# Thirteen norms of the residual stream: the token's factor multiplied in behind the products

## The edit

Thirteen norms of X become "late". H gets only the gain, by one DVE product with a scalar operand per tile, as soon as a part of X has been added. The products of H stand in PSUM without the token's factor, and whoever evicts a bank multiplies it in.

- DVE adds ACT's squares up into one tile (`late_norm`); TensorE sums that tile across the partitions behind the first bank of the projection (`late_sums`), once with the factors along the columns (256 columns) and twice with them along the partitions (one column each, for V and H_TOK). The sums, 258 columns, go through ACT's root and DVE's reciprocal (RSTD).
- Banks of q, k, r, the gates and the feed-forwards are now emptied by DVE (`scale_pair`, a product with RSTD); ACT's functions then read SBUF. V and h_tok are still emptied by ACT, with a scale per partition (`copy_scaled`). The router's logits are scaled on DVE, with the bias apart.
- The two double norms take one late norm with both gains multiplied (BOTH_GAINS) and a factor from two sums of squares; X itself is written later, from a sum of its own (`first_sums`, `first_root`, `first_norm`).
- The down products of the feed-forwards wait chunk by chunk for their own inputs (`acted`).
- In `memory` the sums of the memory's norm stand behind the second bank of the query projection (`between` 1) and no longer behind the first.
- Norms of other things (heads, the memory, the mixers' outputs) are unchanged.

The diff, cut to what touches the steps above:

```diff
+            def late_sums(name):
+
+                b = ring_bank((name, 0))
+                pe.wait_ge(sem("squares_summed"), LATE[name] + 1)
+                mm(PS[b][:, 0:T], ones, tile(SQ, 0), True, False, True)
+                for t in range(2):
+                    ins = mm(PS[b][:, T + t:T + t + 1], SQ[:, t * P:(t + 1) * P], ones[:, 0:1], False, True, True)
+                ins.then_inc(banks.filled[b], 1)
...
+            def acted(name):
+
+                return {c: lambda c=c: pe.wait_ge(sem(name), min(4 * c + 4, FT)) for c in range(-(-FT // 4))}
...
-                sums(f"{l}_n{nth}")
-                fm(name, tiles(H, 8), FT // 2, pairs=True, norm=f"{l}_n{nth}")
...
-                down(f"{name}_down", tiles(A, FT))
...
+                between = {0: lambda: late_sums(f"{l}_n{nth}")}
...
+                fm(name, tiles(H, 8), FT // 2, pairs=True, norm=f"{l}_n{nth}", between=between)
+                down(f"{name}_down", tiles(A, FT), before=acted(f"{name}_act"))
...
-                sums(qn)
-                fm(f"{name}_q", tiles(H, 8), q_chunks, norm=qn, between={0: lambda: sums(srcn)})
+                begin_norm(qn)
+                fm(f"{name}_q", tiles(H, 8), q_chunks, norm=qn, between={0: lambda: late_sums(qn), 1: lambda: sums(srcn)})
...
             for t in range(2):
                 for k in range(KT):
                     mm(PS[b][:, t * E:(t + 1) * E], h[k][:, t * P:(t + 1) * P], S("w_router", k * E, (k + 1) * E),
-                       k == 0, False)
-                ins = mm(PS[b][:, t * E:(t + 1) * E], ones[0:1, :], S("b_router")[0:1, :], False, True)
-            ins.then_inc(banks.filled[b], 1)
+                       k == 0, k == KT - 1)
+            mm(PS[b][:, 2 * E:3 * E], ones[0:1, :], S("b_router")[0:1, :], True, True).then_inc(banks.filled[b], 1)
+            late_sums("n_moe")
...
+            def late_root(name):
+
+                n = NORMS[name]
+                b = banks.wait_filled(act, (name, 0))
+                act.activation(RSTD[:, :], PS[b][:, 0:T + 2], ACT.Sqrt, bias=n["eps"],
+                               scale=n["inv"]).then_inc(banks.emptied[b], 1)
...
-                squares(f"{l}_n{nth}", before)
+                squares_only(f"{l}_n{nth}", before)
+                late_root(f"{l}_n{nth}")
...
+                    banks.wait_emptied(act, (name, j))
                     if j >= 2:
-                        banks.wait_emptied(act, (name, j - 2))
-                    act.activation(EX[:, (j % 2) * T:(j % 2 + 1) * T], PS[b][:, 0:T], ACT.Silu).then_inc(sem(f"{name}_silu"), 1)
+                        act.wait_ge(sem(f"{name}_act"), j - 1)
+                    act.activation(TR[:, (j % 2) * T:(j % 2 + 1) * T], EX[:, (j % 2) * 512:(j % 2) * 512 + T],
+                                   ACT.Silu).then_inc(sem(f"{name}_silu"), 1)
...
                 name = "mem2" if l == "b2" else f"{l}_mem"
-                squares(qn, before)
+                squares_only(qn, before)
+                late_root(qn)
                 squares_only(srcn, lambda eng, part: eng.wait_ge(sem(f"{name}_loaded"), 16))
...
+            for t in range(2):
+                for u in range(2):
+                    copy_scaled(("h_tok", t, u), H_TOK[:, t * D + u * 512:t * D + (u + 1) * 512], TOKEN_FACTOR[t])
             for t in range(2):
                 act.wait_ge(sem("router_max"), t + 1)
                 act.activation(GATE_EXP[:, t * E:(t + 1) * E], LOGIT[:, t * 36:t * 36 + E], ACT.Exp,
                                bias=ST[:, 20 + t:21 + t]).then_inc(sem("router_exp"), 1)
-            for t in range(2):
-                for u in range(2):
-                    copy(("h_tok", t, u), H_TOK[:, t * D + u * 512:t * D + (u + 1) * 512])
...
+            def late_norm(name, x_part):
+
+                n = NORMS[name]
+
+                def add_squares(part):
+                    dve.wait_ge(sem("norm_squares"), norm_number[name] + part + 1)
+                    if part:
+                        if "first" in n:
+                            dve.tensor_tensor(tile(R, 0, 2), tile(R, 0, 2), tile(R, 2 * part, 2), ALU.add)
+                        link(dve.tensor_tensor(tile(SQ, 0, 2), tile(SQ, 0, 2), tile(SQ, 2 * part, 2), ALU.add))
+
+                for part in range(4):
+                    x_part(part)
+                    for i in (2 * part, 2 * part + 1):
+                        ins = dve.tensor_scalar(tile(n["dst"], i), tile(n["src"], i), n["gain"](i), None, ALU.mult)
+                    ins.then_inc(sem("norm_results"), 1)
+                    if part:
+                        add_squares(part - 1)
+                add_squares(3)
+                if "first" in n:
+                    dve.tensor_tensor(tile(R, 0), tile(R, 0), tile(R, 1), ALU.add)
+                    link(dve.tensor_tensor(tile(SQ, 0), tile(SQ, 0), tile(SQ, 1), ALU.add))
+                    dve.scalar_tensor_tensor(out=tile(SQ, 0), in0=tile(R, 0), scalar=n["first"]["then"], in1=tile(SQ, 0),
+                                             op0=ALU.mult, op1=ALU.add).then_inc(sem("squares_summed"), 1)
+                else:
+                    dve.tensor_tensor(tile(SQ, 0), tile(SQ, 0), tile(SQ, 1), ALU.add).then_inc(sem("squares_summed"), 1)
+                banks.wait_emptied(dve, (name, 0))
+                dve.reciprocal(RSTD[:, :], RSTD[:, :]).then_inc(sem("factors"), 1)
+                dve.wait_ge(sem("factors"), LATE[name] + 1)
+
...
+            def scale_pair(key, dst, scale=None):
+
+                b = banks.wait_filled(dve, key)
+                halves = lambda ap: ap.rearrange("p (m t) -> p m t", m=2)
+                factor = FACTOR.unsqueeze(1).broadcast_to([P, 2, T])
+                if scale:
+                    ins = dve.scalar_tensor_tensor(out=halves(dst), in0=halves(PS[b][:, :]), scalar=scale, in1=factor,
+                                                   op0=ALU.mult, op1=ALU.mult)
+                else:
+                    ins = dve.tensor_tensor(halves(dst), halves(PS[b][:, :]), factor, ALU.mult)
+                ins.then_inc(banks.emptied[b], 1)
...
+                late_norm(f"{l}_n{nth}", x_part)
+                for j in range(FT + 1):
+                    if j == 5 and "first" in NORMS[f"{l}_n{nth}"]:
+                        first_norm(f"{l}_n{nth}")
+                    if j < FT:
+                        if j >= 2:
+                            dve.wait_ge(sem(f"{name}_act"), j - 1)
+                        scale_pair((name, j), EX[:, (j % 2) * 512:(j % 2) * 512 + 512])
+                    if j:
+                        dve.wait_ge(sem(f"{name}_silu"), j)
+                        at = (j - 1) % 2
+                        dve.tensor_tensor(tile(A, j - 1), TR[:, at * T:(at + 1) * T], EX[:, at * 512 + T:at * 512 + 2 * T],
+                                          ALU.mult).then_inc(sem(f"{name}_act"), 1)
...
-                norm_out(qn)
+                late_norm(qn, x_part)
+                scale_units(f"{name}_q", Q, range(2), None if kq else 1 / 16)
                 norm_out(srcn)
+                if not kq:
+                    scale_units(f"{name}_q", Q, range(2, 4), 1 / 16)
...
+
+            late_norm("n_ffn", x_added_part("w_out"))
+            for j in range(FT + 1):
+                if j < FT:
+                    if j >= 2:
+                        dve.wait_ge(sem("conv_act"), j - 1)
+                    scale_pair(("conv", j), SCALED[:, (j % 2) * 512:(j % 2) * 512 + 512])
+                if j:
+                    convolve(j - 1)
...
             for l in ("l0", "l1"):
-                swiglu(l, 1)
-                norm_out(f"{l}_nmix")
...
+                scale_units(f"{l}_q", Q, range(4))
+                scale_units(f"{l}_k", K, [0])
                 norm_out(f"{l}_nq")
+                scale_units(f"{l}_k", K, range(1, 4))
...
+                    scale_units("iq", R, [0])
                     norm_out("l0_nik")
+                    scale_units("iq", R, [1])
```

More of the change, by code:

```diff
@@ L1106, in link, with copy_scaled @@
                 act.wait_ge(sem("act_steps"), steps[0])
+            def copy_scaled(key, dst, factor):
+                b = banks.wait_filled(act, key)
+                act.activation(dst, PS[b][:, :], ACT.Identity, scale=factor).then_inc(banks.emptied[b], 1)
             def copy(key, dst, src=lambda b: PS[b][:, :], func=ACT.Copy, scale=1.0):
```

301 lines of the change are left out of this document (182 added, 119 removed).

## The computation

```python
def rmsnorm(x, g):
    xf = x.astype(jnp.float32)
    y = xf * lax.rsqrt(jnp.mean(xf * xf, axis=-1, keepdims=True) + EPS)
    return (y * g.astype(jnp.float32)).astype(x.dtype)

# first_block
h = rmsnorm(x, norm_mix);  proj = h @ w_in          # chunked GLA, block attention, gates
x = x + mixed @ w_out
h = rmsnorm(x, norm_ffn)
u = causal_dwconv(h @ w_up, conv_w, conv_b);  a, bval = jnp.split(u, 2, axis=-1)
x = x + (jax.nn.silu(a) * bval) @ w_down
x = rmsnorm(x, norm_final)
# second_block: x + mixer(rmsnorm_2(x)), x + memory attention(rmsnorm_2(x)),
#               x + 32 experts, 4 a token, behind a router (rmsnorm_2(x)); rmsnorm_2(x)
# third_block, two layers
h = h + 0.5 * swiglu(rmsnorm_3(h, g), wg, wu, wd)
h = h + mixer(rmsnorm_3(h, mix_g))                   # l0: index scores, sparse + difference attention
h = h + memory_xattn(rmsnorm_3(h, mg), rmsnorm_3(mem, sg), wq, wkv, qg, kg, wo)
h = h + 0.5 * swiglu(rmsnorm_3(h, g), wg, wu, wd)
```

## Where the time went without the edit

| | |
|---|---|
| median of 3 runs | 3430.02 us (3429.18 to 3434.62) |
| profiled execution, its own time | 3434.8 us |
| its span | 3432.7 us |
| mean granted clock of TensorE | 0.965 of full |
| PE busy | 3186.9 us, 93% |
| DVE busy | 667.4 us, 19% |
| ACT busy | 526.2 us, 15% |
| moved | 721.98 MB, 210 GB/s over the span |

### Profiler output for the unedited kernel

How to read it: one execution, slowest core, us unless ns; L and a number is a source line. 1 busy time by engine, 2 the same in 40 slices (tenths; PEclk the granted TensorE clock), 3 DMA queues, 4 the chain that set the end, 5 groups by cost and what they waited for, 6 DMA issues and landing times.

```text
span 3432.7 us, 34481 instructions
## 1 busy us (share of the span) xinstructions
PE 3186.9 (93%) x14366; PEld 2275.2 (66%) x14366; DVE 667.4 (19%) x1545; ACT 526.2 (15%) x1054; POOL 12.0 (0%) x20
## 2 busy tenths in 40 slices
PE   8999999889999999998987999979999999999998
PEld 5787888667734343433333888757688888766887
DVE  0121320231111111111111100353200100344100
ACT  1220210121111111111111000132200000232100
POOL 0000000000000000000000000000000000000000
PEclk9899999899899999999999999989999999999999
DMA  7242334214299999999998335312343444513341
GB/s 286 80 147 98 130 140 171 98 62 147 82 429 428 428 428 429 428 429 428 428 429 376 123 147 184 145 51 86 112 158 147 147 147 147 196 56 129 123 147 61
DMA packets 52073, 721.98 MB, mean 210 GB/s; under 512 B 5676, under 2 KB 5676, under 8 KB 8320
## 3 DMA queue, kind: packets, MB, share of 16 engines
q1 hardware_dynamic: 48672, 705.73, 51.6%
q0 software_dynamic: 3296, 14.69, 1.2%
HBM read 719.28 MB, written 1.12 MB: 210 GB/s over the span
## 4 chain that ended last, share of the span: by engine, by line
PE 73%; DMA 15%; DVE 5%; ACT 1%; issue 1%; SPq 0%; ACTq 0%; POOL 0%; DVEq 0%; POOLq 0%
PE ps L491 61%; DMA sb_a<-stream 8%; DMA sb_weights<-stream 7%; PE ps L944 5%; PE ps L966 4%; PE ps L886 2%; PE ps L921 2%; DVE sb_squares L1420 2%; PE ps L629 1%; DVE sb_h L1422 0%; DVE sb_softmax_stats L1454 0%; ACT sb_squares L1143 0%; DVE sb_k L1422 0%; DVE sb_a L1777 0%; ACT sb_squares L1150 0%
## 5 line engine op out<-in xcount | busy, mean ns | idle before, releaser
L491 PE MATMUL ps<-sb_h,sb_weights 128*128 128x256 f32 x5200 | 1152.4, 385 | 41.4 <-DVE sb_h L1422 40.4
L491 PEld LDWEIGHTS ps<-sb_h,sb_weights 128*128 128x128 f32 x5200 | 1003.6, 193 | 188.9 <-issue 44.5
L944 PE MATMUL ps<-sb_weights,sb_k 128*64 128x512 f32 x1792 | 461.8, 609 | 28.8 <-DMA sb_weights<-stream 25.4
L491 PE MATMUL ps<-sb_a,sb_weights 128*128 128x256 f32 x1888 | 412.2, 381 | 12.8 <-issue 5.1
L491 PEld LDWEIGHTS ps<-sb_a,sb_weights 128*128 128x128 f32 x1888 | 360.5, 191 | 64.5 <-issue 6.6
L944 PEld LDWEIGHTS ps<-sb_weights,sb_k 128*64 128x64 f32 x1792 | 143.9, 140 | 315.2 <-issue 280.5
L966 PE MATMUL ps<-sb_weights,sb_k 128*64 128x512 f32 x768 | 238.3, 616 | 52.0 <-DMA sb_a<-stream 29.0
L491 PE MATMUL ps<-sb_o,sb_weights 128*128 128x256 f32 x1024 | 225.1, 381 | 8.6 <-DVE sb_o L1422 4.2
L491 PEld LDWEIGHTS ps<-sb_o,sb_weights 128*128 128x128 f32 x1024 | 195.0, 191 | 37.2 <-issue 5.5
L966 PEld LDWEIGHTS ps<-sb_weights,sb_k 128*64 128x64 f32 x768 | 72.8, 141 | 194.3 <-issue 194.3
L1420 DVE RECIPROCAL sb_squares<-sb_squares 128x512 f32<-128x512 f32 (+1 forms) x49 | 130.5, 2664 | 309.7 <-ACT sb_squares L1143 309.7
(11 more groups left out here) (223 smaller groups left out, 1898.4 us busy)
## 6 DMA issues: line engine op xcount, KB each, us to landing
sb_weights<-stream SPq DMA_DIRECT2D x303, 2048.0 KB, 12.4
sb_a<-stream SPq DMA_DIRECT2D x32, 2048.0 KB, 18.3
sb_a<-tables POOLq DMA_DIRECT2D x2, 2048.0 KB, 16.2
sb_o<-mem POOLq DMA_DIRECT2D x3, 1024.0 KB, 10.1
sb_a<-tables POOLq DMA_DIRECT2D x2, 1536.0 KB, 14.1
sb_a<-tables POOLq DMA_DIRECT2D x2, 1024.0 KB, 8.2
sb_small<-small SPq DMA_DIRECT2D x1, 1390.0 KB, 9.2
sb_x<-x SPq DMA_DIRECT2D x1, 1024.0 KB, 4.9
```

Of the source, the lines that this page charges most:

```text
L491: ins = pe.matmul(out, lhsT, rhs, start=start, stop=stop, skip_group_check=skip)
L944: ins = pe.matmul(ps[own[e], :], XG[:, k * PAIR + e * LOT:k * PAIR + (e + 1) * LOT], w[e][:, k * 512:(k + 1) * 512], start=k == 0, stop=k ...
```

## Measured

Run time went down by 3.2%.

The changed kernel took 3315.68 us (median of 4 runs, 3315.64 to 3332.22) where the kernel before took 3432.2 in the same comparison: 0.9675 of it, 95% interval 0.9648 to 0.9702. The forecast was 3322, with a range of 3300 to 3352. The profiled execution was the slowest of the four: 3332.22 us, span 3330.4, granted clock 0.968; the three others had 0.975. A fifth execution on record, outside this median, took 3323.57 us at 0.972.

What follows compares the result with a forecast made beforehand. TensorE's own line of work, three quarters of the chain, was taken as the bound. Gains 73 + 35 + 9.6 + 6 less 11.8, 3, 1.2 and 0.6 made 107 us; 3434.8 - 107, 4.8 lower for a median: 3322, range 3300 to 3352.

Steps and rivals of the forecast that it cites:

- The nine plain norms: From the down product's end to the next projection's first eviction: 8.1 us each after the change, gain 73 us.
- The second price: Low clock behind TensorE's wait at a norm: granted clock 0.71 of full in the ten microseconds from 353 at n_ffn.
- The double norms: At n_mix2 and n_final2 (l0_n1): gains of 17.8 and 17 us, together 35; at the second a stall of 2 to 2.5.
- The down starts: Feed-forward down products wait only for their own chunk's inputs: gain 4.5 + 5.1 = 9.6 us.
- The router: From last down matmul to first maximum 9.6 us instead of 18.1, first exponential about 2 late: gain 6 us.
- (a) The memories: In l0 and l1 the memory's sums move behind query's last bank, uncovered: 5.9 us each, -11.8 us.
- (b) The indices: In l0 VectorE's three mask memsets move behind the last iq bank's scaling and delay the index scores: -3 us.
- (c) The start: At the kernel's start nothing is gained and the late sums cost 0.9, up to 5 at low clock: -1.2 us.
- (d) The moved evictions: 162 evictions go from ScalarE (0.60) to VectorE (0.69), hidden except some six: -0.6 us.
- Rival 1: The 46 us gained ahead of the expert stage are swallowed by its stream-rate loads: 3368 us, chance 5%.
- Rivals 2 and 3: 2: VectorE's order takes half the plain norms' gain, 3350 to 3375, 13%; 3: feed-forwards paced by ScalarE-VectorE loop, 3487, 3%.
- Rival 4: The clock never falls at the memories and doubles, and stalls are shorter: 3290 to 3308 us, chance 9%.

Runs made afterwards that it cites:

- experiment 3: Kernel before, with eight useless matmuls ahead of the first bank behind eleven norms: median 3421.64 us against 3433.96, ratio 0.9958.
- experiment 6: Three small edits to the changed kernel, one profile each; at l0_n1, all X parts before any squares: second bank 9.3 us behind the first instead of 12.5.
- experiment 4: Changed kernel, with the feed-forwards' down products waiting for all their inputs again: median 3348.45 us, 27.5 us more than the change.
- the first profile: The changed kernel's profiled execution, slowest of its four: 3332.22 us, span 3330.4, granted clock 0.968.
- experiment 5: Changed kernel, with l0's and l1's memory loaded early into R and its norm inside the mixer's output product: median 3313.57 us, 7.4 less than the change.
- experiment 1: Changed kernel, unedited, profiled a second time: median 3320.96 us, profiled span 3314.0; a 9.0 us low-clock spell in the gated attention, present in the earlier profile, was absent.

## Afterwards

### Why the prediction was right

The time lies 6 us below the forecast and inside its range. The sum as written gives 3434.8 - 107 - 4.8 = 3323; the forecast says 3322. The terms, by their own steps:

- **The nine plain norms: 73 forecast, 76 measured.** 7.7 us each instead of 8.1: the bank's 7.07, and the second bank starts 0.63 behind it, where the prediction had 7.0, 0.2 for the eviction and 0.9 for the late sums. The one-column matmuls took 0.36 for four records, 0.09 each, near the row of eight columns that I took (0.11) and far from the issue floor of about 25 ns that the Trainium skill states (TensorE: Matmul & The Clock Gate, Back-to-back issue gap) for an isolated matmul. The 76 are 19 of clock (experiment 3), nine waits of 3.36 (30), and the rest, by subtraction, TensorE's own work: each sum needs seven matmuls of 256 columns fewer. The second price that the prediction named was real; it was a quarter of this term.
- **The double norms: 35 forecast, 33 measured.** n_mix2 gave its 18. At l0_n1 the stall was where I put it, VectorE's parts 2 and 3 behind the squares, but it was 2.7 us in two waits with low clock beside them, so 15 and not 17 came back; experiment 6 takes another 3.2 from that place.
- **The down starts: 9.6 forecast, about 11 measured**, from the second bank to the end of the down product (6.2 for the conv, 1.0 to 1.5 for a SwiGLU). At the conv 4.6 are the wait and 1.7 are low clock behind it, which the prediction put at nothing. Undone in the changed kernel they cost more (experiment 4): the term was read from the kernel before, where the last unit had no scaling ahead of it.
- **The router: 6 forecast, 2.1 and 3.7 measured** at the first expert product. This is the term that I mis-sized most. I gave the late evictions of h_tok 2 us; with the table load behind them they delayed the first exponential by 3.6 (4.0 behind the maximum, 0.4 before). And in the first profile the router's products ran at the low clock, which I had as the lower bound.
- **(a) The memories: -11.8 forecast, -10 measured.** Both waits are 3.36 us, as read from the earlier trace rows; the clock took 2.9 in l1 and nothing in l0, and that in all seven profiles that have both waits (9.9 to 10.1 us for the bank in l1, 7.1 in l0). The prediction said that the place was forced. It was forced only as long as the memory is loaded into O: with another buffer experiment 5 gets the whole price back.
- **(b) The indices: -3 forecast, -3.1 measured. (c) The start: -1.2 forecast, nothing measured**: the next product on another operand began at 42.04 where it began at 42.10 before. **(d) The moved evictions** are hidden, as forecast; here the rule of the Trainium skill (VectorE: DVE Perf Modes, Specifications) on which engine lies closer to PSUM fits the durations (0.69 and 0.60) and not the end.
- **Rival 1** (the expert stage swallows what lies ahead of it) is refuted: the stage's work was reached 39.6 us earlier and ended 39.3 us earlier. **Rivals 2 and 3** show in no wait: TensorE never waits for a bank of a feed-forward or of a projection that VectorE holds, beyond the 1.0 us at the index scores. **Rival 4** held at n_mix2 and at l0's memory, where the clock stayed, and not at l0_n1 or l1's memory.

These terms sum to 76 + 33 + 11 + 3 - 10 - 3 = 110 us. The second profile is 118.7 us shorter than that of before, but 10.5 of these lie ahead of w_out, where the spell of experiment 1 is missing and no term stands: the terms have 108 to explain. The first profile is 102.3 us shorter, 1.5 of it ahead of w_out; the 7 us to the second are its longer mixers and expert stage (experiment 1).

That the median came out below the forecast and not above it is in part luck. The three executions near 3315.6 us have the granted clock of the second profile, 0.975; the one whose profile has the spell took 3332.22, 10 us above the forecast. No step of the prediction had the spell come or go.

On the clock, the Trainium skill (TensorE: Matmul & The Clock Gate, The HAM clock gate) says that it follows how busy TensorE was just before, and that idleness brings it to half. Experiment 3 agrees: filling the waits and nothing else took eight of the nine first banks from 8.8 to 10.2 us down to 7.15. At the ninth, l1_nmix, the same wait had left the clock at 1.00, so a wait of this length does not lower it every time.

### What to carry to other kernels

A factor that commutes with a matmul can stand behind it: what the matmul waits for is then only what does not commute. A short wait of TensorE should be priced twice, by its length and by what the work behind it may lose at half clock (here 0 to 3.1 us at a bank of 7), and a profile of the kernel with the gap filled by useless matmuls tells the two apart. Where a transfer seems to force a place in the order, ask first whether only its target buffer does.

### What the runs showed of the hardware

- The same kernel in two executions: 336.0 and 345.0 us to the same point, by one spell of half clock behind the same instructions. Nine profiles of the change and its variants had one value or the other, nothing between but for the few us of their edits.
- A wait of 3.36 us, with the same work around it, cost 2.8 to 2.9 us of clock in l1 and none in l0, in all seven profiles that have both waits.
- Useless matmuls in such a wait kept the granted clock at 1.00, and the nine stretches together took 126.5 us where they took 145.6.
- A matmul of one column with its own stationary operand took 0.09 us a record in float32.
